# Decoder layer: half of v's channels and the gated unit as split products, three experts' rows summed by TensorE, the last norm in two pairs

## The diff under test

- v's tiles 2 and 3 become split products. ScalarE rounds their half of the weights, VectorE makes the remainder, and the remainders u_lo, written over u, are made right after v's tile 1 instead of after tile 3.
- The gated unit becomes a split product: glu's weights and the input (after gelu) are rounded and their remainders made ahead of those of the pooled branch and of the weights v0.
- The load of the first half of the stored gates moves from ahead of the weights v0 to ahead of v1.
- The rows of three experts (13, 14 and 15) instead of two are kept on the chip and brought back by TensorE; y_d has 13 experts. The third selection is built and transposed behind expert 8. VectorE's remainders of experts 13 and 14 are made inside the loop over experts. TensorE ends tile by tile: all three experts of a tile, then the next tile.
- VectorE waits for the rows of y_d tile by tile, and the last norm takes its reciprocal roots for tiles 0 and 1, and then for 2 and 3, with products by the gain in between.

```diff
@@ -19,7 +19,7 @@
 SLOTS = N_TILES * CAP
-N_TURN = 2
+N_TURN = 3
 N_BACK = NE - N_TURN
...
@@ -147,6 +148,8 @@
         memT, mem_hi, mem_lo = (r.rearrange("p (k t) -> p k t", k=KD) for r in (greg[:, 4096:6144], ring_r[5][:, 0:2048], greg_r[:, 4096:6144]))
+        yg_hi, yg_lo = by_k(hreg_r[:, 2048:4096]), by_k(ring_r[5][:, 2048:4096])
+        vw_hi = hreg_r[:, 0:2048].rearrange("p (k n) -> p k n", k=KD)
         ygT = memreg[:, :].rearrange("p (k t) -> p k t", k=4)
...
@@ -190,10 +193,10 @@
         sel, sel_2 = (ar(at_, NT * CAP).rearrange("p (t c) -> p t c", t=NT) for at_ in (3660, 3100))
-        turn_m = ar(4050, 2 * NT * N_TURN).rearrange("p (s t n) -> p s t n", s=2, t=NT)
+        turn_m = ar(4048, 2 * NT * N_TURN).rearrange("p (s t n) -> p s t n", s=2, t=NT)
         turn_w = ar(3260, 2 * NT * NE).rearrange("p (s t n) -> p s t n", s=2, t=NT)
         side, moved = (ar(at_, 8).rearrange("p (s t) -> p s t", s=2) for at_ in (4090, 4100))
-        selT = [memreg_r[0:CAP, SEQ * i:SEQ * (i + 1)] for i in range(N_TURN)]
+        selT = [memreg_r[0:CAP, 0:SEQ], memreg_r[0:CAP, SEQ:2 * SEQ], poolw_r[0:CAP, :]]
         xg = [greg[0:CAP, D * a:D * (a + 1)] for a in range(2)]
...
@@ -390,6 +395,9 @@
+        glu_parts = tuple(r[:, 2048 * x:2048 * (x + 1)].rearrange("p (k n) -> p k n", k=4) for x, r in ((1, ring_r[CH["glu"] % RAW]), (0, ring_r[CH["glu"] % RAW])))
+        vw_lo, vw = (chunk("v", 8, of)[:, :, HALF // 2:HALF] for of in (ring_r, ring))
+
         def expert_chunk(slot, k):
...
@@ -402,12 +410,15 @@
         n_chunks = len(EXPERT_CHUNKS)
-        free_early = [chunk_slot(CHUNK_AT[1, N_BACK]), chunk_slot(CHUNK_AT[2, N_BACK - 1])]
+        free_early = [chunk_slot(CHUNK_AT[1, NE - 2]), chunk_slot(CHUNK_AT[2, NE - 3])]
         y_slot = chunk_slot(CHUNK_AT[0, NE - 1])
         over_slots = [chunk_slot(j) for j in range(n_chunks - 3, n_chunks)]
         assert len({*free_early, y_slot, *over_slots}) == RING
         yg = [[ring[f][:, D * t:D * (t + 1)] for t in range(NT)] for f in free_early]
-        yt_hi, yt_lo = ([ring_r[y_slot][0:CAP, D * (2 * i + x):D * (2 * i + x + 1)] for i in range(N_TURN)] for x in range(2))
+        yt_hi, yt_lo = ([greg_r[0:CAP, 6144 + D * (1 - x):6144 + D * (2 - x)]]
+                        + [ring_r[y_slot][0:CAP, D * (2 * i + x):D * (2 * i + x + 1)] for i in range(N_TURN - 1)] for x in range(2))
+        o_ysb = ring[free_early[0]][0:CAP, 0:D]
+        Y_STORED = [16 * len(range(a, N_BACK, 2)) for a in range(2)]
         y_banks = lambda e: (bank[0], bank[1]) if e == NE - 1 else (bank[4], bank[5])
...
@@ -425,7 +436,7 @@
-        SEL_AT = {4: 0, 6: 1}
+        SEL_AT = {4: 0, 6: 1, 8: 2}
         w13 = (exp_w1[0].rearrange("e (p k) f -> e p k f", p=P), exp_w3[0].rearrange("e (p k) f -> e p k f", p=P))
...
@@ -454,13 +465,13 @@
                     sp.wait_ge(kern_stored, 64)
-                    sp.wait_ge(zero_stored, 48)
+                    sp.wait_ge(zero_stored, 64)
                     dst = ring[c % RAW][:, :].rearrange("p (g x) -> p g x", g=SSM_G)
                     for m in range(LCH):
                         sp.dma_start(dst[SSM_C * m:SSM_C * (m + 1), :, :],
                                      kern_d[:, :, SSM_C * m:SSM_C * m + P].rearrange("g c x -> c g x")).then_inc(toep_loaded, 16)
                     continue
-                if name == "v0":
+                if name == "v1":
...
@@ -634,7 +645,7 @@
             for a in range(2):
-                pool.wait_ge(y_stored[a], 16 * N_BACK // 2)
+                pool.wait_ge(y_stored[a], Y_STORED[a])
             for s in range(2):
...
@@ -704,9 +715,10 @@
                 act.activation(u_hi[at_], uT[at_], ACT.Copy).then_inc(u_rounded, 1)
-
-            act.wait_ge(zero_stored, 48)
-            act.wait_ge(inv_zeroed, 16)
+            act.wait_ge(*loaded("v"))
+            act.activation(vw_hi, vw, ACT.Copy).then_inc(vw_rounded, 1)
+
+            act.wait_ge(zero_stored, 64)
             def v_drained(m):
...
@@ -815,10 +827,15 @@
             k_drained(0)
+            act.wait_ge(*loaded("glu"))
+            act.activation(glu_parts[0], chunk("glu", 4), ACT.Copy).then_inc(glu_hi_ready, 1)
             k_drained(1)
             for m in range(4):
                 act.wait_ge(*drained("yT", m))
                 act.activation(ygT[:, m, :], vT[:, m, :], ACT.Gelu_apprx_tanh).then_inc(gelu_ready, 1)
+            for m in range(4):
+                act.wait_ge(gelu_ready, m + 1)
+                act.activation(yg_hi[:, m, :], ygT[:, m, :], ACT.Copy).then_inc(yg_rounded, 1)
             round_weights("v0")
...
@@ -963,6 +980,8 @@
                     if i == 0 and n == 0:
+                        act.wait_ge(y_stored[1], Y_STORED[1])
+                    if i == 1 and n == 0:
                         act.wait_ge(*product_done(0, NE - 1))
...
@@ -1121,6 +1141,8 @@
             V.tensor_copy(lamL, bank_of("lam", 0)[:, 0:4 * SSM_G].rearrange("p (q g) -> p q g", q=4)).then_inc(dve_drained, 1)
+            dve.wait_ge(vw_rounded, 1)
+            tt(vw_lo, vw, vw_hi, ALU.subtract).then_inc(vw_split, 1)
             dve.wait_ge(*drained("lam", 0))
...
@@ -1139,6 +1161,11 @@
+
+            dve.wait_ge(psum_filled, filled("v", 1))
+            for k in range(KD):
+                dve.wait_ge(u_rounded, 7 + k // 4)
+                tt(u_lo[:, k, :], uT[:, k, :], u_hi[:, k, :], ALU.subtract).then_inc(u_split, 1)
...
@@ -1186,12 +1213,9 @@
             link(scaled(bpow[:, :, 1:5, :], Bb, Bbw, 0, 4))
-            dve.wait_ge(psum_filled, filled("v", 3))
-            for k in range(KD):
-                dve.wait_ge(u_rounded, 7 + k // 4)
-                lo_of(u_lo[:, k, :], uT[:, k, :], u_hi[:, k, :]).then_inc(u_split, 1)
             scaled(bpow[:, :, 5:8, :], Bb, Bbw, 4, 3).then_inc(bpow_ready, 1)
             dve.wait_ge(bpow_ready, 1)
+            dve.wait_ge(psum_filled, filled("v", 3))
             link(scaled(cpow[:, :, 0:4, :], Cy, Cw, 0, 4))
...
@@ -1279,6 +1303,11 @@
                                        op0=ALU.mult, op1=ALU.add).then_inc(dve_drained, 1)
+            dve.wait_ge(glu_hi_ready, 1)
+            lo_of(glu_parts[1], chunk("glu", 4), glu_parts[0]).then_inc(glu_lo_ready, 1)
+            for m in range(4):
+                dve.wait_ge(yg_rounded, m + 1)
+                lo_of(yg_lo[:, m, :], ygT[:, m, :], yg_hi[:, m, :]).then_inc(yg_split, 1)
             for m in range(4):
...
@@ -1564,6 +1593,8 @@
                 i = e - N_BACK
+                if i == 0:
+                    dve.wait_ge(y_stored[0], Y_STORED[0])
                 for n in range(2):
...
@@ -1591,17 +1622,15 @@
                 lo_of(ht_lo, bank[6][:, 0:4 * CAP].rearrange("p (k t) -> p k t", k=4), ht_hi).then_inc(ht_split, 1)
+                if N_BACK < e:
+                    turn_lo(e - 1)
                 if e == 2:
                     early_slots()
                 if e + 1 in SEL_AT:
                     selection(SEL_AT[e + 1])
             dve.wait_ge(tiles_ready, 1)
             n_over = dve.value_load(tile_i[0:1, N_OVER:N_OVER + 1], min_val=0, max_val=N_OVER)
-            turn_lo(NE - 2)
             turn_lo(NE - 1)
-            for s in range(2):
-                for t in range(NT):
-                    dve.wait_ge(back[s][t], 16)
             with dve.If(n_over > 0):
...
@@ -1625,18 +1655,41 @@
-            for t in range(NT):
+            def add_turned(t):
+                for s in range(2):
+                    dve.wait_ge(back[s][t], 16)
                 dve.wait_ge(yt_filled, t + 1)
                 for n in range(2):
                     hs = h[:, t, HALF * n:HALF * (n + 1)]
                     ins = tt(hs, hs, bank[SUM_BANKS[t][n]][:, :], ALU.add)
                 ins.then_inc(combined, 1)
-            dve.wait_ge(combined, 1)
-            tt(yg[1][0], h[:, 0, :], gain_fin, ALU.mult).then_inc(gained, 1)
-            dve.wait_ge(o_squared, NT)
-            rstd(rs_z, ss_o, o_rstd)
-            dve.wait_ge(o_rstd, 1)
-            for t, lo, hi in OUT_PARTS[1:]:
+                dve.wait_ge(combined, t + 1)
+
+            def times_gain(t):
+                tt(yg[1][t], h[:, t, :], gain_fin, ALU.mult).then_inc(gained, 1)
+
+            def final_rstd(q):
+                dve.wait_ge(o_squared, 2 * q + 2)
+                rstd(rs_z[:, 2 * q:2 * q + 2], ss_o[:, 2 * q:2 * q + 2], o_rstd)
+                dve.wait_ge(o_rstd, q + 1)
+
+            def scaled_part(t, lo, hi):
+                ts(yg[0][t][:, lo:hi], yg[1][t][:, lo:hi], rs_z[:, t:t + 1], ALU.mult).then_inc(out_ready, 1)
+
+            add_turned(0)
+            times_gain(0)
+            add_turned(1)
+            times_gain(1)
+            final_rstd(0)
+            add_turned(2)
+            add_turned(3)
+            dve.wait_ge(gained, 2)
+            scaled_part(1, 0, D)
+            times_gain(2)
+            final_rstd(1)
+            dve.wait_ge(gained, 3)
+            scaled_part(2, 0, D)
+            for t, lo, hi in OUT_PARTS[3:]:
```

(69 more changed lines are left out.)

## What the kernel has to compute

```python
def reference(...):                      # x: (1, 512, 1024) float32
    u = rms_norm(h, norm_mix)
    proj = u @ w_in                      # 1024 -> 512 (pool) + 512 (v) + 2048 (gates)
    y_pool = pool_mixer(z_pool, pool_w, pool_scale)
    y_s = gelu(s5_ssm(v_ssm, ...))       # 512 channels
    y_s = y_s * sigmoid(y_s @ glu_w + glu_b)     # the gated unit, 512 x 512
    merged = gates[..., :1024] * (y_pool @ br_pool) + gates[..., 1024:] * (y_s @ br_ssm)
    h = h + merged @ w_out
    h = h + memory_cross_attention(rms_norm(h, norm_x), rms_norm(mem, norm_mem), x_wq, x_wkv, x_wo)
    # top-1 of 4 groups, top-2 of 4 experts in it: 16 experts, D_EXPERT = 512
    for e in range(16):
        hid = silu(z @ w1[e]) * (z @ w3[e])
        out = out + comb[:, e:e + 1] * (hid @ w2[e])
    h = h + out
    return rms_norm(h, norm_final)
```

## Where the time went without the edit

| what | value |
|---|---|
| three timed runs | 839.19, 844.15, 845.01 us (median 844.15) |
| the profiled execution: its own time, its span | 842.76 us, 840.6 us |
| granted TensorE clock, mean over the span | 0.963 |
| PE busy, DVE busy, ACT busy, POOL busy | 92%, 70%, 51%, 11% |
| chain that ended last | PE 84%, DMA 6%, DVE 4%, POOL 2%, ACT 2% |
| median landing of a y_d store | 9.9 us |

### One profiled run, no edit

The page is one execution under the profiler, slowest core; times in us unless marked ns, Lnnn a source line. Parts: engine busy times, 40 slices in busy tenths (PEclk is TensorE's granted clock), DMA queues, the critical chain, the costliest instruction groups (busy, mean ns, idle before and its releaser), DMA issues.

```text
span 840.6 us, 9537 instructions
## 1 busy us (share of the span) xinstructions
PE 775.5 (92%) x3814; PEld 597.0 (71%) x3814; DVE 591.8 (70%) x801; ACT 424.6 (51%) x470; POOL 95.8 (11%) x154
## 2 busy tenths in 40 slices
PE   2999999999999999989999965899999999999980
PEld 2468987889958888878768854577777777777760
DVE  5799999945273493542557456699989899888835
ACT  5544634223274230253443231677788877787722
POOL 5000010110000000000010002108201010000260
PEclk9999999999999999989999975999999999999995
DMA  9604135946955424322030573699999999999683
GB/s 244 207 1 171 59 117 135 127 149 213 341 196 216 172 83 180 110 92 100 1 101 0 233 297 127 237 398 350 323 376 391 398 401 400 387 384 425 249 168 122
DMA packets 44925, 182.43 MB, mean 217 GB/s; under 512 B 8528, under 2 KB 12688, under 8 KB 38416
## 3 DMA queue, kind: packets, MB, share of 16 engines
q1 hardware_dynamic: 36496, 155.46, 51.8%
q0 software_dynamic: 6672, 20.83, 9.0%
q10 hardware_dynamic: 1712, 5.52, 1.7%
HBM read 167.39 MB, written 18.34 MB: 221 GB/s over the span
## 4 chain that ended last, share of the span: by engine, by line
PE 84%; DMA 6%; DVE 4%; POOL 2%; ACT 2%; issue 1%; SPq 0%; DVEq 0%; POOLq 0%; ACTq 0%
PE bank L1658 80%; PE bank L1661 4%; POOL hreg L642 2%; DMA slot<-in_w_in_dram 2%; DMA slot<-in_x_wkv_dram 2%; DMA hreg<-y_d,slot_e 1%; DVE slot_r L1045 1%; DMA greg<-z_d,idx_first 1%; DVE areg L1045 1%; DVE areg_r L1045 1%; ACT ureg L1027 1%; DMA y_d<-greg 0%; DVE slot L1640 0%; ACT slot_r L723 0%; ACT greg_r L883 0%
## 5 line engine op out<-in xcount | busy, mean ns | idle before, releaser
L1658 PE MATMUL bank<-slot_r 128*128 128x512 f32 (+1 forms) x640 | 194.0, 370 | 0.7 <-DVE slot_r L1045 0.7
L1658 PE MATMUL bank<-slot_r,greg_r 128*96 128x512 f32 (+1 forms) x416 | 154.4, 396 | 0.0
L1658 PEld LDWEIGHTS bank<-slot_r 128*128 128x128 f32 x640 | 116.1, 188 | 22.1 <-DVE slot_r L1045 1.5
L1045 DVE TENSOR_TENSOR slot_r<-slot,kvreg_r 128x2048 fp32r<-128x2048 f32 x48 | 109.6, 2286 | 20.2 <-ACT kvreg_r L913 19.9
L1045 DVE TENSOR_TENSOR slot_r<-slot,ureg_r 128x2048 fp32r<-128x2048 f32 x48 | 109.3, 2285 | 10.9 <-ACT ureg_r L913 10.0
L913 ACT ACTIVATE kvreg_r<-slot 128x2048 fp32r<-128x2048 f32 x48 | 91.7, 1914 | 17.9 <-PE bank L1658 17.9
L913 ACT ACTIVATE ureg_r<-slot 128x2048 fp32r<-128x2048 f32 x48 | 91.8, 1915 | 15.8 <-PE bank L1658 15.4
L1658 PEld LDWEIGHTS bank<-slot_r,greg_r 128*96 128x96 f32 (+1 forms) x416 | 72.0, 173 | 24.1 <-issue 0.5
L1658 PE MATMUL bank<-kvreg_r,greg_r 128*96 128x512 f32 x256 | 85.7, 406 | 2.5 <-DVE greg_r L1045 2.5
L1045 DVE TENSOR_TENSOR slot_r<-slot,slot_r 128x2048 fp32r<-128x2048 f32 x34 | 76.3, 2287 | 14.1 <-ACT slot_r L723 13.9
L1658 PE MATMUL bank<-ureg_r,greg_r 128*96 128x512 f32 x256 | 83.1, 396 | 0.0
(11 more groups left out here) (262 smaller groups left out, 1200.1 us busy)
## 6 DMA issues: line engine op xcount, KB each, us to landing
slot<-in_exp_w_dram SPq DMA_DIRECT2D x48, 2048.0 KB, 18.3
slot<-in_w_in_dram SPq DMA_DIRECT2D x6, 2048.0 KB, 9.4
slot<-in_x_wkv_dram SPq DMA_DIRECT2D x4, 2048.0 KB, 9.4
y_d<-greg ACTq DMA_DIRECT2D x14, 384.0 KB, 9.9
gate_d<-greg POOLq DMA_DIRECT2D x16, 256.0 KB, 4.2
greg<-gate_d SPq DMA_DIRECT2D x2, 2048.0 KB, 9.2
slot<-in_w_out_dram SPq DMA_DIRECT2D x2, 2048.0 KB, 10.0
slot<-in_x_wq_dram SPq DMA_DIRECT2D x2, 2048.0 KB, 10.9
```

Source lines behind the costliest of these rows:

```text
L1045: return V.tensor_tensor(out=o_, in0=a, in1=b, op=op)
L1658: return nc.tensor.matmul(o_, lhsT=l_, rhs=r_, start=first, stop=last)
```

## Expected

TensorE was taken to bound the kernel through both changed projections, and the added rows coming back from y_d its end; -2.3 - 2.4 - 5.6 + 0.4 = -9.9 us on 844.15 gave 834.3 us, range 830 to 840.

## Timing with the edit

New time over old: 0.9831, so faster.

| | before | after |
|---|---|---|
| median of the timed runs | 844.58 us (839.19 to 845.25) | 828.94 us (828.83 to 830.35) |
| ratio | | 0.9831, 95% interval 0.9804 to 0.9857 |
| the profiled execution: its own time, its span | 842.76 us, 840.6 us | 829.03 us, 827.0 us |
| granted TensorE clock | 0.963 | 0.973 |

The changed kernel is 1.7% faster.

The account below looks back on a forecast made before the run.

Parts of the forecast that it names:

- the gated unit: Gated unit: 16 steps shrink by 2.7 us, v0's split at 241.2, TensorE's end of the unit at 240.5; -2.4 us.
- the tail: Tail: last y_d store about 17.7 us earlier, gathers end near 815, TensorE then sets the pace; -5.6 us.
- the end of that sum: Tail, after TensorE's matmuls end at 822: last sum, second norm and outputs to about 830.6, against 836.2 before.
- v: Front, two tiles of v: 13.75 us becomes 11.1, less about 0.3 for u_lo's first slice; -2.3 us.
- The selection: Building the third selection costs +0.4 us.
- The strongest rival: glu's load lands late, v1 and bp queue, gathers delay last weights: 4 us each, 846 us; over 1% slower 0.05.

## Afterwards

### Why the prediction was right or wrong

The kernel went from 844.58 to 828.94 us (ratio 0.9831, 0.9804 to 0.9857), where 834.3 was forecast with a range down to 830. The forecast was right that it gets faster, and why, in all three places; it took too little for the gated unit and for the tail, and the range ended 1.1 us too high. Of the 13.6 us by which the profiled spans differ, 12.7 are in the three changed places, against 10.3 in the forecast's terms for them. Of the 15.6 us between the medians the forecast's 9.9 lacked 5.7: 2.4 in those three places, less 0.4 that the expert stage lost more than assumed, 1.7 in stretches that nobody changed, and 2.0 because the profiled pair lies closer together than the medians.

**The main cause is the tail, 7.3 us of 13.6.** Before, VectorE's first sum of the rows (the step that adds TensorE's product to h) waited for the last of the eight gathers, and everything behind it stood in a row: 31.1 us from the last but one rounding of expert 15's rows to the end. After, it is 23.85. With two experts' rows on the chip and the old ending (all gathers awaited first, one root for all four tiles), the changed kernel had a tail of 31.1 us again. The third expert alone brings it to 25.45, the tile-by-tile ending with roots in pairs alone to 26.4: 5.65 and 4.7 us, 7.25 together, each read from one profiled execution. They overlap because they attack the same wait: the one makes the gathers land before TensorE is done, the other lets the first tiles be finished while the last gathers land. The forecast gave 5.6 us to the two and named the gathers' earlier end as what opens the tail, which is right. The step that was mis-sized is the end of that sum, the way from the last TensorE product to the last store: the last scaled part ended 20.7 us after that rounding instead of 26.75 (6.0 us, forecast 5.6), and behind it the stores took 3.1 us instead of 4.4, since only the last parts are left to store when VectorE is done. That 1.2 us was not in the sum: it kept the old drain.

**v: right, 2.1 us measured for 2.3.** The forecast took a rounded step at 0.69 us against 0.86 in full precision. The two tiles took 11.18 us instead of 13.75, and the first slice of the remainder cost TensorE about 0.5 us instead of the 0.3 assumed. No run undid this part; the stretch from the transposes ahead of it to the transposes of v took 12.7 to 12.8 us in all six kernels that have it, and 14.86 before. By 72 rounded matmuls in 16.58 us and 32 full-precision ones in 13.75, two to a step, a step of three rounded matmuls costs 0.69 us and one in full precision 0.86, that is 3.7 of the rounded ones. The Trainium skill (FP8 and Floating Point Precision, TensorE Precision Notes) says that true FP32 takes four passes through the array; by that alone, as an estimate, a step of three passes would save a quarter, and the trace has 19%. The measured number decides.

**The gated unit: the mechanism was right, 3.3 us measured for 2.4.** The forecast said that the earlier v0, with the gates' load moved behind it, makes room for the shorter product, and that the split of v0 would end 0.7 us after TensorE needed it. It ended 0.2 us late: the split came 0.9 us sooner than assumed, and TensorE's end of the unit 0.4. The runs show how much this rests on the move. With the gates' load put back ahead of v0, the time from the transposes of v to the first product with v0 is 193.03 us, the same as before the change, so the split product gains nothing; with the unit plain and the load moved, 0.9 us are gained; with both 3.3. That is 2.4 us for the split once the load is moved, of the 2.7 that it saves on TensorE. In the four kernels with this front unchanged the stretch took 189.7 to 190.2 us, so less than half a us isn't to be read from it.

**The selection and the expert stage: 0.4 forecast, 0.8 measured.** The forecast put 0.4 us on building the third selection. An expert period of 18.1 instead of 17.7 us now comes three times and not twice, at the selections. The stage as a whole can't show so little: from the middle of the attention's output projection to that last but one rounding it took 347.8 us before and 348.6 after, 349.2 and 348.5 in the two kernels without the third selection, and 351.4 in the one with the plain unit, which differed only far ahead of it.

**What the sum could not hold.** 0.7 us come from an earlier start: the transposes behind v's tile 1 began at 35.1 us instead of 35.8, and between 35.1 and 35.9 over seven kernels. 1.1 us come from the query products, 136 matmuls that nobody touched: 33.6 us before, 32.6 after, and between 31.0 and 33.6 over seven kernels. And the profiled execution of before (842.76 us) was faster than its median, so the medians differ by 15.6 us and the profiled pair by 13.7. These are luck of the pair, and the range should have had room for them.

**The strongest rival came half true, at a cost of 0.2 us at most.** The forecast's way to a slower kernel was that ScalarE stands at glu's load with the drain of the keys and gelu behind it. It does stand there. Timeline of ScalarE after the change:

```profile
218.47 1.92 ACT L831 ACTIVATE slot_r<-slot 128x2048 fp32r<-128x2048 f32 x1 [10.99 <-DMA slot<-in_glu_w_dram]
220.29 0.58 ACT L821 ACTIVATE kvreg<-bank 128x512 f32<-128x512 f32 x1
...
224.28 2.18 ACT L838 ACTIVATE hreg_r<-memreg 128x512 fp32r<-128x512 f32 x4
226.36 3.71 ACT L735 ACTIVATE slot_r<-slot 128x2048 fp32r<-128x2048 f32 x2
```

It waits 11 us, but TensorE is busy with the keys until 226.3, and the first remainder of the unit's input is ready by then. The weights v1 came 3.85 us after ScalarE was ready for them and those behind v1 in time, and the earlier gathers, issued from 773.6 on, did not hold up the last experts: from ScalarE's rounding of expert 13's hidden rows to that of expert 15's it took 32.2 us, against 32.1 before.

**What the forecast and this account leave open: the issue of the gathers.** In the kernel before, the chain to the first sum runs through GpSimd's issuing of the gathers, and three of the eight issues took 3.65, 2.22 and 6.01 us instead of 1.54: 7.3 us more, of the 30.7 from the first issue to the last landing. Each ended 1.4 to 1.5 us after a 128x2048 subtraction of VectorE that ran during it (rows below, under the hardware). No run moved those subtractions, so how much of the 7.3 us would come back isn't shown.

### What to carry to other kernels

Two measures against one wait don't add (5.65 and 4.7 us, 7.25 together), and a measure that needs another gives nothing without it: build the four combinations before a gain is put down to either. A shorter product pays only when what comes next is ready; look for the load that ends that wait and move it first, as one 2 MB transfer behind another decided here whether a product shorter by 2.7 us was worth 2.4 us or nothing. And when the last norm is a long chain of small steps, let it begin on the first tiles while the last rows are on their way.

### What the runs showed of the hardware

- A wait of TensorE of 3.2 us cost more than itself: the granted clock was 0.82 over the next 8.4 us (a mix of the 2.4 and the 1.2 GHz level) and the work behind took 1.43 us longer, where the same work after a wait of 0.2 us had 1.00. After a wait of 0.7 us, in the kernel before, it took the same 87.88 us as after 0.2.
- The same 136 query products, behind the same wait of TensorE (3.2 us, before and after), took 33.6, 32.6, 32.6, 33.6, 33.5, 32.6 and 31.0 us in seven kernels. Granted clock of the first 6 us of it in the kernels before and after (busy us of PE, PEld, DVE, ACT, POOL, then clock, DMA share, GB/s):

```profile
360.17:366.00 5.83, 5.83 (x14) 4.57 (x15) 2.90 (x16) 5.83 (x8) 0.00 (x0) 0.51 0.34 130
```

```profile
354.08:360.00 5.92, 5.92 (x19) 4.71 (x20) 2.99 (x16) 5.92 (x8) 0.00 (x0) 0.71 0.35 130
```

  The Trainium skill (TensorE: Matmul & The Clock Gate, What's actually happening) says that the number of matmuls at the lower clock varies between runs of one kernel. These rows fit that, though they are of different kernels that are alike in this stretch: 14 matmuls before and 19 after in the first 6 us, and 2.7 us between the extremes of the seven.
- The issue of a gather on GpSimd took 1.53 or 1.54 us in 19 of the 56 cases of seven kernels, and 2.0 to 6.0 us in the other 37. All 37 ended 1.4 to 1.5 us after the end of a 128x2048 subtraction of VectorE, with both operands in SBUF, that ran during the issue; during the 19 short ones none ran. One pair of the kernel before, GpSimd and then VectorE (its two subtractions end at 803.50, the issue at 804.91):

```profile
798.90 6.01 POOL L642 DMA_INDIRECT hreg<-y_d,slot_e  x1 [0.30 <-issue]
```

```profile
799.04 4.46 DVE L1045 TENSOR_TENSOR slot_r<-slot,ureg_r 128x2048 fp32r<-128x2048 f32 x2
```

  Neither the stream of expert weights nor the gathers in flight go with it: before, the first issue took 3.65 us while the DMA engines moved nothing, and four later ones 1.53 to 1.54 us each while they moved 163 GB/s. It is a coincidence in time in every case; no run took the subtractions away.
